# Modulated front tiles by broadcast rows and DMA transposes in an eight-core encoder trunk

**Trace summary.** How to read it: one execution, slowest core, us unless ns; L and a number is a source line. 1 busy time by engine, 2 the same in 40 slices (tenths; PEclk the granted TensorE clock), 3 DMA queues, 4 the chain that set the end, 5 groups by cost and what they waited for, 6 DMA issues and landing times.

```text
span 2721.7 us, 52571 instructions; the slowest of 8 cores (2682.4 to 2721.7 us)
## 1 busy us (share of the span) xinstructions
PE 2401.9 (88%) x15819; PEld 1384.4 (51%) x16080; DVE 1646.8 (61%) x2033; ACT 1234.2 (45%) x2559; POOL 1139.6 (42%) x1014
## 2 busy tenths in 40 slices
PE   4679899979979997999979999977799979999977
PEld 2434375444436643455635666644366635666642
DVE  0345663255566424555546888976645556898978
ACT  1432022153212214466613666646566614666643
POOL 2334202321430133034322888872043323898870
PEclk9789999989999998899989999988899999999999
DMA  9961664167257326526065979778534075988776
GB/s 164 170 107 26 132 209 63 16 198 188 34 98 243 47 32 170 178 24 79 1 129 152 134 119 133 116 132 226 191 34 69 1 161 136 129 126 124 119 142 224
DMA packets 511660, 324.97 MB, mean 119 GB/s; under 512 B 377864, under 2 KB 461832, under 8 KB 511390
## 3 DMA queue, kind: packets, MB, share of 16 engines
q1 hardware_dynamic: 334464, 241.33, 34.6%
q0 software_dynamic: 176928, 80.26, 25.4%
HBM read 263.37 MB, written 67.11 MB: 121 GB/s over the span
## 4 chain that ended last, share of the span: by engine, by line
PE 60%; DMA 15%; DVE 8%; issue 7%; ACT 6%; POOL 2%; SPq 1%; ACTq 0%; DVEq 0%; POOLq 0%
PE bank L848 19%; PE bank L1211 11%; PE bank L1000 5%; PE bank L1058 4%; PE bank L919 4%; DMA arena<-xs_scratch 4%; PE bank L1245 4%; PE bank L1228 4%; PE bank L1197 3%; DMA arena<-x 3%; DMA wr<-ada_w 3%; DMA xs_scratch<-arena 3%; PE bank L837 1%; DVE tt L1730 1%; PE bank L1045 1%
## 5 line engine op out<-in xcount | busy, mean ns | idle before, releaser
L848 PE MATMUL bank<-hT,wr 128*128 128x512 bf16 x2979 | 687.8, 383 | 18.4 <-DMA arena<-pool_w 9.7
L1844 DVE TENSOR_TENSOR_SCAN arena<-arena,bank 128x2048 f32<-128x2048 f32 (+15 forms) x256 | 607.4, 2408 | 97.1 <-ACT arena L1530 97.1
L1000 PE MATMUL bank<-ow,yT 128*128 128x512 bf16 x1999 | 475.4, 393 | 35.2 <-DVE tt L1730 32.0
L848 PEld LDWEIGHTS bank<-hT,wr 128*128 128x128 bf16 x3072 | 302.2, 99 | 371.1 <-issue 31.2
L1530 ACT ACTIVATE arena<-bank 128x512 f32<-128x512 f32 (+3 forms) x640 | 331.2, 536 | 142.4 <-PE bank L1228 62.5
L1211 PE MATMUL bank<-hT,wr 128*128 128x512 bf16 x1504 | 385.4, 382 | 2.0 <-issue 0.4
L1000 PEld LDWEIGHTS bank<-ow,yT 128*128 128x128 bf16 x2048 | 204.2, 101 | 289.8 <-issue 80.7
L747 POOL TENSOR_TENSOR xt<-arena 128x2048 bf16<-128x2048 f32 (+7 forms) x86 | 245.8, 2858 | 80.1 <-DVE arena L1844 79.9
L1211 PEld LDWEIGHTS bank<-hT,wr 128*128 128x128 bf16 x1536 | 143.6, 99 | 145.4 <-issue 5.2
L1228 PE MATMUL bank<-arena 128*128 128x512 bf16 (+3 forms) x562 | 192.0, 343 | 19.0 <-ACT arena L1530 12.7
L1506 ACT ACTIVATE arena<-bank 128x512 bf16<-128x512 f32 x192 | 114.6, 597 | 206.9 <-PE bank L1211 188.7
(11 more groups left out here) (162 smaller groups left out, 3544.5 us busy)
## 6 DMA issues: line engine op xcount, KB each, us to landing
arena<-xs_scratch SPq DMA_DIRECT2D x80, 512.0 KB, 6.5
arena<-x SPq DMA_DIRECT2D x48, 512.0 KB, 7.5
xs_scratch<-xt SPq DMA_DIRECT2D x48, 512.0 KB, 6.2
xs_scratch<-arena SPq DMA_DIRECT2D x48, 512.0 KB, 5.4
xt<-xs_scratch SPq DMA_DIRECT2D x48, 512.0 KB, 5.8
wr<-even_in_w POOLq DMA_DIRECT2D x40, 512.0 KB, 8.5
wr<-odd_in_w POOLq DMA_DIRECT2D x80, 256.0 KB, 8.1
wr<-ada_w POOLq DMA_DIRECT2D x24, 512.0 KB, 18.9
```

What stands on the lines that cost most here:

```text
L848: mm = e.matmul(pb[:, :], w[:, kc, :], self.hT[:, kc, tg * 512:(tg + 1) * 512], start=(kc == 0), stop=(kc == 7))
L1000: mm = e.matmul(self.banks[obanks[n % nb]][:, :], self.yT[:, j, i * 128:(i + 1) * 128], self.ow[:, j, dh * 512:(dh + 1) * 512], start=(j = ...
L1844: e.tensor_tensor_scan(row, row, bass.AP(one.tensor, one.offset, [[512, 128], [0, L]]), 1.0, op0=ALU.mult, op1=ALU.mult).then_inc(s.d_P, 1)
```

**Timings so far.**

| | us |
|---|---|
| median of 3 runs | 2729.26 (2707.04 to 2740.74) |
| the profiled execution, its time | 2723.21 |
| its span on the slowest core | 2721.7 (cores: 2682.4 to 2721.7) |
| PE busy | 2401.9 (88%) |
| DVE busy | 1646.8 (61%) |
| ACT busy | 1234.2 (45%) |
| POOL busy | 1139.6 (42%) |
| granted PE clock, mean by core | 0.951 to 0.965 of full speed |
| PE in the chain that ended last | 60% |
| DMA in that chain | 15% |

**Reference program.**

```python
def ada_modulate(x, c, norm_g, ada_w, ada_b):
    ada = jax.nn.silu(c) @ ada_w + ada_b
    shift, scale, gate = jnp.split(ada, 3, axis=-1)
    h = rmsnorm(x, norm_g) * (1.0 + scale[:, None, :]) + shift[:, None, :]
    return h, gate[:, None, :]
...
    h, gate_res = ada_modulate(x, c, norm_g, ada_w, ada_b)
    a, u, v, gate = _split(h @ in_w, EVEN_SIZES)     # the odd layer: eight parts
...
    return x + gate_res * (y @ out_w)
```

**Modification.** Fronts 1 to 3 no longer use PE or PSUM. The prologue writes the two modulation rows of each layer, shift and (1 + scale) * norm_g, to a scratch in HBM; before each front SP loads both, broadcast to 128 partitions. DVE multiplies the loaded tile by its rstd and the scale row, POOL adds the shift row and writes bf16 over the tile, and one DMA transposes the 128x1024 tile into hT. Stages wait for the semaphores of these transfers; the first half of the even layer waits for hT by groups of four tiles. Front 0 stays as it was. For the layout of buffers and the prologue the diff is cut.

```diff
+    def sp_rows(self, e, F):
...
+        for o, row in enumerate(self.rows[F][::-1]):
+            src = self.mod[l, b, o * D:(o + 1) * D]
+            e.dma_start(out=row, in_=bass.AP(src.tensor, src.offset, [[0, 128], [1, D]])).then_inc(s.rows, 16)
+    def wait_hT(self, e, F, tiles):
+        for i in tiles:
+            e.wait_ge(self.s.hTl[i % NF], self.n_hT(F, i))
+    def sp_transpose(self, e, F, i):
+        s = self.s
+        e.wait_ge(s.q_sc, NT * F + i + 1)
...
+        e.dma_start_transpose(out=self.hT[:, :, i * 128:(i + 1) * 128], in_=self.xb(F, i)).then_inc(s.hTl[i % NF], 16)
     def sp_front(self, e, F, i):
...
-        if i >= NF:
-            e.wait_ge(s.p_tr, NT * F + i - NF + 1)
+        if i >= NF and F == 0:
+            e.wait_ge(s.p_tr, i - NF + 1)
+        elif i >= NF:
+            self.wait_hT(e, F, (i - NF,))
...
         if F is not None and F < 3:
-            for i in range(3):
+            for i in range(NF):
                 self.sp_front(e, F, i)
         load(0)
         load(1)
-        if F is not None:
-            for i in range(3, NF):
+        if F == 3:
+            for i in range(1, NF):
                 self.sp_front(e, F, i)
         for m in range(NT):
             if m + 2 < NT:
                 load(m + 2)
-            if F is not None and m + NF < NT:
-                self.sp_front(e, F, m + NF)
+            if F is not None:
+                self.sp_transpose(e, F, m)
+                if m >= 1 and m + NF - 1 < NT:
+                    self.sp_front(e, F, m + NF - 1)
...
-            if b == 0 and m in (NB - 3, NB - 2, NB - 1):
-                self.sp_front(e, 3, m - (NB - 3))
+            if b == 0 and m == NB - 3:
+                self.sp_rows(e, 3)
+                self.sp_front(e, 3, 0)
...
     def pool_front(self, e, F, i):
...
+        e.wait_ge(s.d_sc, t - NT + 1)
+        e.wait_ge(s.rows, 32 * F)
+        e.tensor_tensor(self.xb(F, i), xf, self.rows[F][1], op=ALU.add).then_inc(s.q_sc, 1)
...
     def pe_half1(self, e, b):
...
+            if b == 1 and g == 0:
+                self.wait_hT(e, 1, range(4 * tg, 4 * tg + 4))
...
     def pe_out(self, e, l, b, h):
...
-        if F is not None:
-            self.pe_front(e, F, 0)
-            self.pe_front(e, F, 1)
         e.wait_ge(s.ow, 32 * (O + 1))
         for m in range(NT):
             tile(m)
-            if F is not None and m + 2 < NT:
-                self.pe_front(e, F, m + 2)
     def pe_gla(self, e, b):
...
-        e.wait_ge(s.d_ev, NT * (2 + b + 1))
-        e.wait_ge(s.a_hT, NT * (2 + b + 1))
+        self.wait_hT(e, 2 + b, range(NT - NF, NT))
...
-            for i in range(FLEAD):
+            for i in range(NT):
                 self.act_stats(e, b + 1, i)
-            for i in range(NT):
-                if i + FLEAD < NT:
-                    self.act_stats(e, b + 1, i + FLEAD)
-                self.act_evac(e, b + 1, i)
...
+    def dve_front(self, e, F, i):
+        s = self.s
+        xf = self.xf[F][i % NF]
+        e.wait_ge(s.a_rstd, NT * F + i + 1)
+        e.scalar_tensor_tensor(xf, xf, self.frstd[:, i % NF:i % NF + 1], self.rows[F][0], op0=ALU.mult, op1=ALU.mult
+                               ).then_inc(s.d_sc, 1)
...
         if F is not None:
-            self.dve_evac(e, F, 0)
-            self.dve_evac(e, F, 1)
+            e.wait_ge(s.rows, 32 * F)
+            self.dve_front(e, F, 0)
+            self.dve_front(e, F, 1)
...
             if F is not None and m + 2 < NT:
-                self.dve_evac(e, F, m + 2)
+                self.dve_front(e, F, m + 2)
```

More of the change, by code:

```diff
@@ L112, in __init__ @@
         self.out = nc.dram_tensor("out", [NSEQ, S, D], F32, kind="ExternalOutput").ap()
+        self.mod = nc.dram_tensor("mod_rows", [2, NSEQ, 2 * D], F32, kind="Internal").ap()
         self.xs = nc.dram_tensor("xs_scratch", [NSEQ, S, D], F32, kind="Internal").ap()
@@ L146, in alloc @@
         self.scT = sb("scT", [128, 8, NSEQ], BF16)
-        self.abT = [sb("abT%d" % l, [128, 16, NSEQ], F32) for l in range(2)]
-        self.A = [sb("A%d" % l, [128, NSEQ, 8], F32) for l in range(2)]
+        self.abT = sb("abT", [128, 16, NSEQ], F32)
+        self.A = sb("A", [128, NSEQ, 8], F32)
         self.Gb = [sb("Gb%d" % b, [128, D], F32) for b in range(NSEQ)]
@@ L157, in alloc @@
         self.abk = self.yT[0:NSEQ, :, :].rearrange("p a b -> p (a b)").bitcast(F32)[:, 0:6 * D]
+        self.ngk = self.yT[0:NSEQ, :, :].rearrange("p a b -> p (a b)").bitcast(F32)[:, 6 * D:8 * D]
         self.arow = cv([2, 512], F32, part=NSEQ)
@@ L173, in alloc @@
         self.gB = cv([D], F32)
+        rowA = self.arena[:, 1024:1024 + D]
+        rowS = self.wTf.rearrange("p a b -> p (a b)")
         assert self.ar_off * 4 <= ARENA_BYTES - 8 * D
@@ L212, in alloc @@
         self.w = [self.xt[0][:, :].bitcast(BF16), self.xt[1][:, :].bitcast(BF16), self.g1[:, :].bitcast(BF16)]
-        odd_xf = [v.bitcast(F32) for v in (self.sqT[0], self.skT[0])]
-        odd_xf += [self.sv[0].rearrange("p a b -> p (a b)").bitcast(F32), self.PA[0][:, 0:D],
-                   self.PA[1][:, 0:D], self.PA[2][:, 0:D]]
+        odd_xf = [v.rearrange("p a b -> p (a b)").bitcast(F32) for v in self.sv]
+        odd_xf += [self.sqT[1].bitcast(F32), self.skT[1].bitcast(F32), self.PA[0][:, 0:D], self.PA[1][:, 0:D]]
+        odd_rows = tuple(v.bitcast(F32) for v in (self.sqT[0], self.skT[0]))
+        self.rows = [None, (rowA, rowS), (rowA, rowS), odd_rows]
         self.xf = [even_xf, even_xf, even_xf, odd_xf]
@@ L243, in semaphores @@
         s.p_cols = sem("pe_cols"); s.d_pro = sem("dve_prologue"); s.a_sc = sem("act_scT")
-        s.abk = sem("abk_dma")
+        s.abk = sem("abk_dma"); s.ngk = sem("ngk_dma"); s.d_row = sem("dve_mod_rows"); s.modst = sem("mod_rows_store")
+        s.rows = sem("mod_rows_load"); s.d_sc = sem("dve_front_scaled"); s.hTl = [sem("hT_dma%d" % i) for i in range(NF)]
         s.p_ada = sem("pe_ada"); s.d_ada = sem("dve_arow"); s.p_adaT = sem("pe_adaT"); s.d_abT = sem("dve_abT")
@@ L348, in sp_program @@
         e.dma_start(out=self.abk, in_=bass.AP(ab.tensor, ab.offset, [[0, NSEQ], [1, 6 * D]])).then_inc(s.abk, 16)
+        ng = d["norm_g"]
+        e.dma_start(out=self.ngk, in_=bass.AP(ng.tensor, ng.offset, [[0, NSEQ], [1, 2 * D]])).then_inc(s.ngk, 16)
         for i in range(NF):
@@ L363, in sp_program @@
         for l in range(2):
+            e.wait_ge(s.d_row, 6 + 2 * l)
+            e.wait_ge(s.d_ada, 6 * l + 4)
+            e.dma_start(out=self.mod[l], in_=self.abk[:, 3 * D * l:3 * D * l + 2 * D]).then_inc(s.modst, 16)
+        self.sp_rows(e, 1)
+        for l in range(2):
             for b in range(NSEQ):
+                if l == 0 and b == 1:
+                    self.sp_rows(e, 2)
                 self.sp_out(e, l, b, 0)
@@ L370, in sp_program, with n_hT, xb @@
             e.wait_ge(s.xst[k], self.n_tile(7, 12 + k))
+    def sp_rows(self, e, F):
+        s = self.s
+        l, b = divmod(F, 2)
+        e.wait_ge(s.modst, 32)
+        if F == 1:
+            e.wait_ge(s.q_g1, 2)
+            e.wait_ge(s.q_even, 9)
+        else:
+            e.wait_ge(s.q_sc, NT * F)
+        if F == 3:
+            e.wait_ge(s.p_sO, 2 * (NB - NP))
+        for o, row in enumerate(self.rows[F][::-1]):
+            src = self.mod[l, b, o * D:(o + 1) * D]
+            e.dma_start(out=row, in_=bass.AP(src.tensor, src.offset, [[0, 128], [1, D]])).then_inc(s.rows, 16)
+    def n_hT(self, F, i):
+        return 16 * ((F - 1) * len(range(i % NF, NT, NF)) + i // NF + 1)
+    def wait_hT(self, e, F, tiles):
+        for i in tiles:
+            e.wait_ge(self.s.hTl[i % NF], self.n_hT(F, i))
+    def xb(self, F, i):
+        return self.xf[F][i % NF].bitcast(BF16)[:, 0:D]
+    def sp_transpose(self, e, F, i):
+        s = self.s
+        e.wait_ge(s.q_sc, NT * F + i + 1)
+        if i == 0 and F < 3:
+            e.wait_ge(s.p_u, 32 * F)
+        elif i == 0:
+            e.wait_ge(s.p_sG, 32)
+        e.dma_start_transpose(out=self.hT[:, :, i * 128:(i + 1) * 128], in_=self.xb(F, i)).then_inc(s.hTl[i % NF], 16)
     def sp_front(self, e, F, i):
@@ L382, in sp_front @@
         elif F == 3:
-            e.wait_ge(s.p_sO, 2 * (NB if i >= 3 else NB - NP))
+            e.wait_ge(s.p_sO, 2 * (NB if i >= 1 else NB - NP))
         if l == 1:
@@ L560, in pool_front @@
         t, k = NT * F + i, i % NF
-        e.wait_ge(s.a_rstd, t + 1)
         xf = self.xf[F][k]
-        e.tensor_scalar(xf, xf, self.frstd[:, k:k + 1], 1.0, op0=ALU.mult, op1=ALU.mult).then_inc(s.q_sc, 1)
+        if F == 0:
+            e.wait_ge(s.a_rstd, t + 1)
+            e.tensor_scalar(xf, xf, self.frstd[:, k:k + 1], 1.0, op0=ALU.mult, op1=ALU.mult).then_inc(s.q_sc, 1)
+            return
+        e.wait_ge(s.d_sc, t - NT + 1)
+        e.wait_ge(s.rows, 32 * F)
+        e.tensor_tensor(self.xb(F, i), xf, self.rows[F][1], op=ALU.add).then_inc(s.q_sc, 1)
     def pool_half1(self, e, b):
         s = self.s
-        e.wait_ge(s.p_tr, NT * (b + 1))
+        if b == 0:
```

(52 more changed lines are left out.)

**After the run.** Slower: a run takes 2.8% more time than it did.

The changed kernel took 2806.55 us (median of 4 runs, 2797.16 to 2947.28); the one before 2735.0 us beside it. The ratio is 1.0285, 95% interval 1.0167 to 1.0403: slower, by about 78 us (2803.4 against 2725.7 us by the means of undisturbed runs); as the interval starts at 1.0167, that it is slower is clear, and that it is so by more than 2% is likely but not certain. The profiled execution took 2798.6 us, its slowest core 2797.1 us. (Either kernel now and then has an execution in which the cores of one die get a lower clock and all is some per cent longer; ratios here, and single times called undisturbed, leave these out.)

The account below looks back on a forecast made before the run. PE, with DMA close behind, was taken to pace the merged stages, and DMA to keep their steady part. Opening gains of 10 to 15 us a front and an earlier even layer, less 4 us at ends, gave 35 us less: 2695 us (2635 to 2770).

Parts of the forecast that it names:

- PE is relieved of 384 transposes, about 65 us: Merged stages: 384 of 512 fp32 transposes leave PE, about 65 of 86.8 us; worth some 60 us if nothing else held.
- A tile then needs about 6.4 us of DMA: Merged stages, steady part: three copies at 4.7 us plus a 1.7 us transpose per tile, against 5.9 us a tile now.
- DVE's multiply fit under 5.9 us: Merged stages: POOL's add, 2.3 us, and DVE's multiply were both to fit within the 5.9 us a tile takes.
- The sum: Whole kernel: gains at the stage openings and an earlier even layer, less losses at front ends, about 35 us less.
- The opening, 10 to 15 us a front: Start of each merged stage: PE's transposes before the first out tile go away, gaining 10 to 15 us a front.
- a little more in the third: Third merged stage's opening, PE busy 20 of 40 us: gain slightly above the 10 to 15 us of a front.
- The end of fronts 2 and 3 loses some 4 us: End of fronts 2 and 3: waiting for the last transfer costs some 4 us.
- The way to the other side: Merged stages: late transposes make SP hold out loads, 20 us more each, to 2790 us; slower by over 2%: chance 0.15.
- The steady part therefore hardly shortens; the gain is the opening: Merged stages: with DMA at 6.4 us a tile against 5.9, only the openings gain, 10 to 15 us a front.

**Why the prediction was wrong.**

It forecast 2695 us, 35 us faster; the change made the kernel 78 us slower by the runs beside it. The main cause is a loop of waits that the change closed in the third merged stage, the last of the three in which front tiles (load, scale, transpose) are worked off between out-projection tiles. The change moved front loads one turn later (tile m+5 in SP's turn m, where it was m+6), and left ACT's order alone, which takes the statistics of front tile m+5 ahead of the final statistics of out tile m. SP's store of out tile m waits for the latter, so each turn waited for a load that it had just issued: 13.0 us a tile, and 182.3 us for the stage where it was 93.9 (means of the eight cores; 177.7 and 95.1 us on core 0). With ACT's statistics taken one tile later, and nothing else changed, the stage took 123.2 us and the kernel 2737.5 us, within 1% of the kernel before. In the kernel before, with ACT's statistics of that front taken one tile earlier and nothing else changed, the stage lengthened by 56 us.

Point by point:

- **PE is relieved of 384 transposes, about 65 us.** They were removed. In the steady part of the first stage (566 to 648 us) PE's busy time was 55.9 of 82 us on core 5, where it had been 67.4 on core 0 before, the granted clock 1.00 where it had been 0.90, and the tile still took 5.8 us. PE did not set the pace any more.
- **"A tile then needs about 6.4 us of DMA."** Mis-sized. The transpose in it was priced by the DMA share of the stick-breaking stage. With POOL's add cut to 64 columns, the tiles whose adds waited for loads passed in 5.5 us each, three copies and a transpose among them.
- **"DVE's multiply fit under 5.9 us."** They fitted, at 5.77 us, and POOL's add took 2.35 us where 2.3 was estimated; but with the multiply DVE became the limit. The sum has no term for DVE's adds becoming longer. Of the two adds per out tile one now starts while POOL's add runs and lasts 2.33 instead of 0.69 us: 1.6 us a tile. With POOL's add cut to 64 of 1024 columns in the first two of these stages, they became shorter by 25 us together (14.4 and 10.2 us by the means of the eight cores). The Trainium skill, page "SBUF — State Buffer", section "Who interferes with whom", states that a `tensor_tensor` with both inputs in SBUF contends with GpSimd's reads, and its section "SBUF: two separate sides" that whichever starts second fully blocks; the trace agrees, with the DVE add that starts 0.57 us into POOL's add ending 0.54 us after it. By that rule the product from PSUM should be free of it, and it is, 0.68 us throughout.
- **The opening, 10 to 15 us a front, "a little more in the third".** It was 9.5, 11.2 and 9.1 us (from the last matmul of the stage before to the first out matmul, means of the eight cores), and all of it went away. So it was right in kind and near the lower end in size. The third was not longer: the 40 us in which PE was busy for 20 hold the end of the stage before, the opening and the first out tiles.
- **"The end of fronts 2 and 3 loses some 4 us."** PE stood idle for 9.2 us on core 0 ahead of the linear attention of the first odd pair and 15.8 us ahead of the second, where before it stood idle for 1.6 us ahead of the second and not at all ahead of the first. The last transpose is issued in SP's last turn, after a store that waits for DVE; landing is only 3.7 us of it. This is one of the two reasons why the version without the loop still takes 123.2 us for the third stage where it took 93.9; the other is DVE's pace there, 6.96 us a tile or 111 us for 16.
- **The way to the other side**, to 2790 us, is near the time measured, but by chance. It was named as 20 us in each stage, from transposes that land late and hold the out tiles' loads. The stages lost 1, 11 and 88 us. SP did hold loads, but not for that: with plain copies in place of the transposes of front 3 the lap was 12.7 us against 13.0, and the stage 2 us shorter of 182.

The step that failed is the one that carried the third stage over from the first: "The steady part therefore hardly shortens; the gain is the opening", with "a little more in the third". The steady part of the third stage did not stay as it was, but went from 6.8 to 13.0 us a tile. Only the third stage has the final norm on ACT between load and store, and there the order of three in-order engines, not anyone's busy time, made the lap. The code showed it, lead 5 on both sides; the profile before did not, as its lap covered two tiles or more (front loads at 1880.5, 1901.6 and 1916.8 us in its chain on core 0, at 6.8 us a tile).

What stays open: the kernel without the loop is about 21 us over the one before on the same chip. In the profiled executions the mean span of the eight cores is 12.6 us longer, and the stages account for 12: the openings gave 30, the three stretches took 1, 11 and 29. The other 8 us were not isolated, and the runs are few.

**What to carry to other kernels.**

When a load moves by one tile, list for each in-order engine which tile it has in hand in turn m, and follow the ring store, load, statistics, store: its length falls on one tile if the load is needed in the turn that issues it (13.0 us a tile here), and on two or more if it is a turn old. When work goes from PE to DVE and POOL, add it to DVE's sum per tile, and count a DVE add of two SBUF tiles that starts while POOL's add runs as lasting until POOL is done (only adds met it here). An engine that becomes idle while the period stays says that another was right behind it: here DVE at 5.77 us, and behind it the loads at 5.5.

**What the runs showed of the hardware.**

- A DMA transpose of a 128x1024 bf16 tile held SP's issue for 1.8 us (L423, median of 48 on core 5; 1.3 to 5.8 us), a plain copy of 512 KB for 0.32 us (L470, median), and the copy in 256-byte pieces for 0.75 us (median of 16). With six buffers and one issuing engine this is part of the lap.
- A share of 1.06 to 1.11 of the DMA engines at 301 to 338 GB/s was reached over 50 us of the first stage with transposes between large copies, more than the 230 GB/s of before. The transposes landed in 5.7 us (median), the last one of a stage in 3.7.
- POOL was not slowed by the overlap (2.34 to 2.40 us in all 48 adds on core 5); the DVE add bore all of it.
- In the waiting third stage the granted clock was 0.71 on core 5, a mean between the levels of 1.2 and 2.4 GHz, with PE busy 49.0 of 117 us; in the first, at 55.9 of 82 us, it was 1.00, which is 2.4 GHz throughout. By the recorded instructions an out matmul took 0.345 us of PE there (49.0 us for 142) and 0.233 us in the first stage (55.9 for 240), so a stage that waits also gets slower matmuls; these cost nothing here, as PE was not what it waited for.
